# Plain float32 products in the latent attention's output projection and in the router, and expert weights in the split rings

**Profile.** How to read it: one execution, slowest core, us unless ns; L and a number is a source line. 1 busy time by engine, 2 the same in 40 slices (tenths; PEclk the granted TensorE clock), 3 DMA queues, 4 the chain that set the end, 5 groups by cost and what they waited for, 6 DMA issues and landing times.

```text
span 1236.2 us, 18363 instructions
## 1 busy us (share of the span) xinstructions
PE 1197.4 (97%) x7857; PEld 809.0 (65%) x7857; DVE 479.8 (39%) x710; ACT 450.0 (36%) x695; POOL 28.6 (2%) x49
## 2 busy tenths in 40 slices
PE   7999999999999999999999999989999998999998
PEld 6887888888877444435333543433688876888886
DVE  4686555545675410001000000002666664555542
ACT  6646435335685101000200100011675656434430
POOL 4000000000000000000000000010100000000000
PEclk9999999999999999999999999989999999999999
DMA  9745655544446999999999999999952350856430
GB/s 308 255 139 204 198 178 173 195 148 145 156 153 251 420 419 421 421 421 419 421 422 420 420 422 421 420 419 386 347 188 104 137 168 1 273 171 203 171 136 34
DMA packets 88018, 330.89 MB, mean 268 GB/s; under 512 B 5995, under 2 KB 13888, under 8 KB 64384
## 3 DMA queue, kind: packets, MB, share of 16 engines
q1 hardware_dynamic: 85040, 322.35, 68.4%
q0 software_dynamic: 2736, 7.27, 1.7%
q10 hardware_dynamic: 160, 0.07, 0.0%
HBM read 326.26 MB, written 3.41 MB: 267 GB/s over the span
## 4 chain that ended last, share of the span: by engine, by line
PE 91%; DVE 3%; ACT 3%; DMA 1%; issue 1%; SPq 0%; ACTq 0%; DVEq 0%
PE bank L1761 16%; PE bank L1763 16%; PE bank L1762 16%; PE bank L2113 13%; PE bank L2119 9%; PE bank L2172 7%; PE bank L2189 3%; PE bank L2095 2%; DMA raw_over_hi<-in_moe_w_down 1%; PE bank L1856 1%; DVE w_lo L416 1%; PE bank L2152 1%; PE bank L1873 1%; PE bank L1900 1%; PE bank L2209 1%
## 5 line engine op out<-in xcount | busy, mean ns | idle before, releaser
L416 DVE TENSOR_TENSOR w_lo<-raw,w_hi 128x2048 fp32r<-128x2048 f32 (+3 forms) x118 | 258.0, 2200 | 169.0 <-ACT w_hi L411 168.8
L411 ACT ACTIVATE w_hi<-raw 128x2048 fp32r<-128x2048 f32 (+3 forms) x118 | 216.3, 1843 | 165.1 <-PE bank L1763 160.3
L1761 PE MATMUL bank<-w_hi,xT_hi 128*128 128x512 f32 (+2 forms) x672 | 256.5, 382 | 3.0 <-issue 1.5
L1763 PE MATMUL bank<-w_hi,xT_lo 128*128 128x512 f32 (+2 forms) x672 | 253.4, 377 | 0.0
L1762 PE MATMUL bank<-w_lo,xT_hi 128*128 128x512 f32 (+2 forms) x672 | 253.1, 377 | 0.0
L1502 DVE TENSOR_TENSOR e_act<-bank,e_act 128x512 f32<-128x512 f32 x20 | 13.8, 692 | 345.1 <-PE bank L2113 188.7
L1761 PEld LDWEIGHTS bank<-w_hi,xT_hi 128*128 128x128 f32 x672 | 126.8, 189 | 27.0 <-issue 3.7
L1763 PEld LDWEIGHTS bank<-w_hi,xT_lo 128*128 128x128 f32 x672 | 126.7, 188 | 22.9
L1762 PEld LDWEIGHTS bank<-w_lo,xT_hi 128*128 128x128 f32 x672 | 126.9, 189 | 21.8
L895 ACT ACTIVATE eT<-bank 128x512 f32<-128x512 f32 x20 | 11.5, 596 | 157.3 <-PE bank L2152 157.3
L1761 PE MATMUL bank<-w_hi,ffn_hi 128*128 128x512 f32 x176 | 68.7, 390 | 0.0
(11 more groups left out here) (444 smaller groups left out, 1459.4 us busy)
## 6 DMA issues: line engine op xcount, KB each, us to landing
raw<-in_w_gate_up SPq DMA_DIRECT2D x22, 1024.0 KB, 5.2
raw<-in_moe_w_gate SPq DMA_DIRECT2D x15, 1024.0 KB, 23.2
raw_over_hi<-in_moe_w_gate SPq DMA_DIRECT2D x15, 1024.0 KB, 25.7
raw_over_lo<-in_moe_w_up SPq DMA_DIRECT2D x15, 1024.0 KB, 26.3
raw<-in_moe_w_down SPq DMA_DIRECT2D x14, 1024.0 KB, 19.9
raw_over_hi<-in_moe_w_down SPq DMA_DIRECT2D x14, 1024.0 KB, 23.3
raw_over_lo<-in_moe_w_down SPq DMA_DIRECT2D x14, 1024.0 KB, 23.2
raw_over_lo<-in_moe_w_gate SPq DMA_DIRECT2D x13, 1024.0 KB, 26.2
```

The source lines that it names most:

```text
L411: nc.scalar.activation(w_hi[:, slot, :n], raw[:, slot, :n], ACT.Copy).then_inc(stream.high, 1)
L416: nc.vector.tensor_tensor(w_lo[:, slot, :n], raw[:, slot, :n], w_hi[:, slot, :n].bitcast(F32), ALU.subtract).then_inc(stream.low, 1)
L1761: mm(dst, a_hi, b_hi, start=start, stop=False)
L1763: return mm(dst, a_lo, b_hi, start=False, stop=stop)
```

**Old kernel.**

| of the kernel before | |
|---|---|
| median of the runs | 1237.94 us |
| span of the profiled execution | 1236.2 us |
| PE (TensorE matmul) busy | 1197.4 us, 97% |
| DVE (VectorE), ACT (ScalarE) busy | 479.8 us, 450.0 us |
| the chain that ended last | PE 91%, DVE 3%, ACT 3%, DMA 1% |
| DMA, 390 to 400 us: share of the 16 engines, GB/s | 1.01, 428 |
| DMA, 700 to 800 us | 1.01, 421 |
| PE busy in the same 100 us, granted clock | 100.00 us, 1.00 |

**Task.**

```python
def mla_mixer(h, cos, sin, w_down, q_a_norm, kv_a_norm, w_uq, w_ukv, q_norm, k_norm, w_o):
    ...
    for blk in range(seq // Q_BLOCK):
        ...
        p = jax.nn.softmax(jnp.where(mask, scores, neg), axis=-1).astype(v.dtype)
        outs.append(jnp.einsum('bhqk,bkhd->bqhd', p, v[:, :end]))
    o = jnp.concatenate(outs, axis=1).reshape(bsz, seq, N_HEADS * V_HEAD_DIM)
    return o @ w_o

def moe_swiglu(h, router, w_gate, w_up, w_down):
    bsz, seq, d = h.shape
    ht = h.reshape(bsz * seq, d)
    probs = jax.nn.softmax((ht @ router).astype(jnp.float32), axis=-1)
    vals, idx = lax.top_k(probs, TOP_K)
    wts = vals / jnp.sum(vals, axis=-1, keepdims=True)
    gates = jnp.einsum('tk,tke->te', wts, jax.nn.one_hot(idx, N_EXPERTS, dtype=jnp.float32)).astype(h.dtype)
    out = jnp.zeros_like(ht)
    for e in range(N_EXPERTS):
        out = out + gates[:, e:e + 1] * swiglu(ht, w_gate[e], w_up[e], w_down[e])
    return out.reshape(bsz, seq, d)
```

**Modification.** The attention's value parts are kept as plain float32 in `xT_plain`, and the output projection multiplies them with `raw` directly. The pieces of that projection are no longer split. The normed input of the router is evicted once per block, two blocks by ScalarE and two by VectorE, and serves as the stationary side of plain products with 8 columns. The order of the 19 slots changes: the slots over the split rings come right behind the first two, and they, like one of the slots beside, wait only for the end of the up projections; the four slots over `raw` wait for one piece each of the output projection. The order of slots in the last expert changes with it.

```diff
-LAST_SLOTS = (*range(16, 19), *range(2, 16), *range(16, 19), 6, 7, 8, 9)
+BACK_SLOTS, SPLIT_SLOTS, XLO_SLOT, MORE_SLOTS, XHI_SLOT = (0, 1), range(2, 10), 10, (13, 14, 15), 18
+RAW_SLOTS = (11, 12, 16, 17)
+LAST_SLOTS = (16, 17, 18, *range(2, 16), 18, *range(2, 8))
...
-            elif n < 2:
+            elif slot in RAW_SLOTS:
+                nc.sync.wait_ge(W1.used, start_of["mla_out"] + RAW_SLOTS.index(slot) + 1)
+            elif slot in MORE_SLOTS:
+                nc.sync.wait_ge(sem("values_in_psum"), before("mla", "values_in_psum") + HEADS)
+            elif slot == XHI_SLOT:
+                nc.sync.wait_ge(sem("moe_product"), 1)
+            else:
                 nc.sync.wait_ge(W1.used, start_of["mla_uq"] + UQ_GROUPS)
-            elif n < 2 + RING:
-                nc.sync.wait_ge(W1.low, MOE0 + n - 2 - RING + 1)
-            elif n < 2 + 3 * RING:
-                nc.sync.wait_ge(W1.used, MOE0 - RING + (n - 2 - RING) // 2 + 1)
-            else:
-                nc.sync.wait_ge(sem("moe_product"), 1)
...
-                norm("moe", x, x_ready["moe"], GAIN_OF["moe"], xT_hi, sumsq, root)
+                table(ACT.Sqrt)
+                for b in (0, 2):
+                    act.wait_ge(sem("xT_turned"), before("moe", "xT_turned") + b + 1)
+                    for j in range(2):
+                        k = 2 * b + j
+                        ins = A_(xT_plain[:, k, :], bank[NORM_BANKS["moe"][b]][:, j * S:(j + 1) * S], ACT.Copy,
+                                 scale=g("norm_ffn1", k))
+                    ins.then_inc(sem("moe_xT_scalar"), 1)
+                act.wait_ge(sem(x_ready["moe"][1][0]), x_ready["moe"][1][1])
+                mean_square("moe", x, sumsq, root)
...
-                attention("mla", HEADS, [(0, P), (P, 3 * P)], opposite, turn,
-                          lambda h, o: (o[:, h, :], bank[1][:, :S]), split_out, 1)
+                attention("mla", HEADS, [(0, P), (P, 3 * P)], opposite, turn, None, None, 1)
...
-                dve.wait_ge(sem("moe_logits"), 1)
+                dve.wait_ge(sem("moe_product"), 1)
...
-                    ins = V.tensor_scalar(L[0][:, t, :], logits[:, t, :], rinv[:, t:t + 1], None, ALU.mult)
+                    ins = V.tensor_scalar(L[0][:, t, :], bank[t][:, S:S + E], rinv[:, t:t + 1], None, ALU.mult)
...
+            def plain_half(w, i, k0, half, start, stop):
+
+                slot = i % RING
+                pe.wait_ge(w.landed[slot], 16 * (i // RING + 1))
+                for k in range(2):
+                    for t in range(T):
+                        ins = mm(bank[OUT_BANKS[half][t]][:, :], xT_plain[:, k0 + k, t * P:(t + 1) * P],
+                                 raw[:, slot, k * D + half * HALF:k * D + (half + 1) * HALF],
+                                 start=(start and k == 0), stop=(stop and k == 1))
+                return ins
...
                 for k in range(KD):
-                    pe.wait_ge(sem("xT_low"), before("moe", "xT_low") + k // 2 + 1)
-                    ins = three(bank[0][:E, :S], router_hi[:, k, :], router_lo[:, k, :], xT_hi[:, k, :], xT_lo[:, k, :],
-                                k == 0, k == KD - 1)
+                    pe.wait_ge(sem("moe_xT_vector" if k // 2 % 2 else "moe_xT_scalar"), k // 4 + 1)
+                    for t in range(T):
+                        ins = mm(bank[t][:, S:S + E], xT_plain[:, k, t * P:(t + 1) * P], router[:, k, :], start=(k == 0),
+                                 stop=(k == KD - 1))
                 ins.then_inc(sem("moe_product"), 1)
+
+                keep_busy(2, 12)
                 pe.wait_ge(sem("moe_routed"), 1)
-                for t in range(T):
-                    ins = turn_(bank[0][:, S + t * E:S + (t + 1) * E], M["logitsT"][:, t * P:(t + 1) * P], ident[:E, :E])
-                ins.then_inc(sem("moe_logits"), 1)
```

More of the change, by code:

```diff
@@ L225, in build @@
             raw_beside = inner.enter_context(nc.sbuf_tensor("raw_beside", [P, 2, CHUNK], F32))
+        with ExitStack() as inner:
+            xT_plain = inner.enter_context(nc.sbuf_tensor("xT_plain", [P, KD, S], F32))
         xT_hi = sb("xT_hi", [P, KD, S], F32R)
@@ L238, in build @@
         router = sb("router", [P, KD, E])
-        router_hi = sb("router_hi", [P, KD, E], F32R)
-        router_lo = sb("router_lo", [P, KD, E], F32R)
+        sb("beside_router", [P, 2 * KD * E])
         forget_w = sb("forget_w", [P, KD, FOX_HEADS])
@@ L293, in build @@
                ahead_of=[P, T, E, E], least=[P, E, E], load=[P, 12, E],
-               raw_more=[P, EXPERT_RING - 16, CHUNK])
+               raw_more=[P, len(MORE_SLOTS), CHUNK])
         M["y"] = y_in_junk
@@ L345, in raw_slots, with ring_of @@
         def raw_slots():
[L347 to L351, removed]
+            views = {s: M["back"][:, 2 * s:2 * s + 2, :].rearrange("p a n -> p (a n)") for s in BACK_SLOTS}
+            for r in range(RING):
+                views[SPLIT_SLOTS[2 * r]] = over_hi[:, (MOE0 + r) % RING, :]
+                views[SPLIT_SLOTS[2 * r + 1]] = over_lo[:, (MOE0 + r) % RING, :]
+                views[RAW_SLOTS[r]] = raw[:, (MOE0 + r) % RING, :]
+            views[XHI_SLOT], views[XLO_SLOT] = raw_beside[:, 0, :], raw_beside[:, 1, :]
+            for j, s in enumerate(MORE_SLOTS):
+                views[s] = M["raw_more"][:, j, :]
+            return [views[s] for s in range(EXPERT_RING)]
+        def ring_of(slot):
+            return (MOE0 + RAW_SLOTS.index(slot)) % RING
         expert_raw = raw_slots()
-        expert_landed = back_landed + [W1.landed[(MOE0 + s) % RING] for s in range(RING)] + [
-            sem(f"expert_landed{s}") for s in range(6, EXPERT_RING)]
-        landings = [0, 0] + [len(range((MOE0 + s) % RING, MOE0, RING)) for s in range(RING)] + [0] * (EXPERT_RING - 6)
+        expert_landed = [back_landed[s] if s in BACK_SLOTS else W1.landed[ring_of(s)] if s in RAW_SLOTS
+                         else sem(f"expert_landed{s}") for s in range(EXPERT_RING)]
+        landings = [len(range(ring_of(s), MOE0, RING)) if s in RAW_SLOTS else 0 for s in range(EXPERT_RING)]
         slot_at, landing_at, owner_before, owners = [], [], [], [None] * EXPERT_RING
@@ L422, in build @@
         heads = {"mla": HEADS, "fox": FOX_HEADS, "mem": MEM_HEADS}
-        gives = {"xT_turned": (4, per_norm), "xT_high": (4, per_norm), "xT_low": (4, per_norm),
+        split_norm = {p: 1 for p in norm_parts if p != "moe"}
+        gives = {"xT_turned": (4, per_norm), "xT_high": (4, split_norm), "xT_low": (4, split_norm),
                  "squares": (T, per_norm), "root": (1, per_norm), "rinv": (1, per_norm),
@@ L429, in build @@
         gives |= {n: (1, heads) for n in ("scores_in_psum", "scores_ready", "exps_done", "probs_ready", "pT_turned", "pT",
-                                          "values_in_psum", "value_high", "value_low")}
+                                          "values_in_psum", "value_high")}
+        gives["value_low"] = 1, {p: n for p, n in heads.items() if p != "mla"}
         def conv_chunk(q):
@@ L450, in ahead @@
                     self.done += 1
-        ENDS1 = MOE0 if "moe" in parts else min(MOE0, start_of.get({"conv": "ffn1_up", "ffn1": "mla_down"}.get(parts[-1], ""), MOE0))
+        ENDS1 = start_of["mla_out"] if "moe" in parts else min(start_of["mla_out"], start_of.get({"conv": "ffn1_up", "ffn1": "mla_down"}.get(parts[-1], ""), MOE0))
+        LOADS1 = MOE0 if parts[-1] not in ("conv", "ffn1") else ENDS1
         ENDS2 = {"moe": 0, "fox": start_of["mem_q"], "mem": start_of["ffn2_up"]}.get(parts[-1], len(last))
@@ L504, in _ @@
                     .then_inc(sem(("loaded_x_left", "loaded_x_right")[half]), 16)
-            for i, (_, view, k, n) in enumerate(first[:min(ENDS1, MOE0)]):
+            for i, (_, view, k, n) in enumerate(first[:LOADS1]):
                 load(i, W1, view, k, n)
@@ L527, in _ @@
                     if i < RING:
-                        last_one = last_use([2 + (i - MOE0) % RING])
+                        last_one = last_use([RAW_SLOTS[(i - MOE0) % RING]])
                         sp.wait_ge(W1.used, MOE0 + last_one + 1 + over * (OVERS * EXPERT_CHUNKS))
@@ L594, in _ @@
                 pool.wait_ge(sem("moe_rows_stored"), 16 * E)
-                pool.wait_ge(W1.used, MOE0 + 1 + last_use([0, 1]))
+                pool.wait_ge(W1.used, MOE0 + 1 + last_use(BACK_SLOTS))
                 for choice in range(2):
@@ L865, in _ @@
                     .then_inc(sem("mla_qk_root"), 1)
-                def split_out(h):
-                    w1.ahead(start_of["mla_out"] + h // 2 - AHEAD)
                 attention("mla", HEADS, [(0, P), (P, 3 * P)], lambda t, h: M["q_scale"][:, 0, t, h:h + 1], turn,
-                          lambda h, o: (o[:, h, :], bank[1][:, :S]), split_out, 1)
-                w1.ahead(start_of["mla_out"] + 3)
+                          lambda h, o: (xT_plain[:, h, :], bank[1][:, :S]), None, 1)
             if "moe" in parts:
                 h_, rt, rc = M["h"], M["rt"], M["rc"]
```

(59 more changed lines are left out.)

**Outcome.** Run time went up by 0.7%.

The changed kernel takes 1246.9 us (median of 4 runs, 1245.09 to 1248.31) against 1237.8 us before: a ratio of 1.007 with a 95% interval of 1.0055 to 1.0085. It is slower by 9.1 us. The profiled execution spans 1244.1 us, 7.9 us more than the one of before (1236.2 us).

A forecast was written before the change was run, and what follows sets the result against it. The prediction took TensorE to bound the kernel around the change, with the experts also needing the weight stream. Terms of -7.7, -0.9 and -1.3 us summed to about -10 us, giving 1227.5 us, range 1222 to 1233 us.

The forecast's parts named there:

- -7.7: Output projection: eight halves fall from 22.1 us to 14.4 us, all on the chain, -7.7 us.
- about 0.43 to 0.46 us: Output projection: claimed time of one plain float32 product of 512 columns, from two of 256 columns read as 0.43 us.
- the way to a slower kernel: Attention and last weights: TensorE waits for the softmax chain between heads, last pieces land 4 us late; about 1242 us, slower 0.03.
- The second term: Router: the reciprocal root sets the ranking's start, about 399.6 us of the old clock instead of 400.55 us, -0.9 us.
- the early reciprocal root: Router: four evictions of 0.39 us leave ScalarE ahead of the mean square; the root still needs both squares.
- The third term: Weight stream: eleven expert pieces start near 341 us, removing most of the 1.5 us of small end waits; -1.3 in the sum.
- the 5.9 us gap ahead of the last expert: End of the experts: this gap names no transfer and was left standing.
- A start of the experts 8.6 us earlier: Expert stage: an 8.6 us earlier start would otherwise run into the weight stream; the lead lets it through.

**Why the prediction was wrong.**

The main cause is the price of a plain float32 product on TensorE. The prediction forecast 1227.5 us, faster, and the kernel became slower, 1246.9 us; its three terms, -7.7, -0.9 and -1.3 us, add up to 1228.0 us. It took the output projection's product of 512 columns at "about 0.43 to 0.46 us". Measured, half a piece of the projection, four such products, takes 3.49 us, or 0.87 us each; the three split products that one of them replaces take 0.69 us (2.76 us for four times three). Eight halves cost 5.8 us more by these rows instead of 7.7 us less (between the end of the up projections and the end of the output projection the traces differ by 5.3 us), and with the plain projection and the early weights but the old router the kernel took 1243.75 us against 1237.95 us.

The step that failed is a reading of the chain of waits. A line of the values' product, 256 columns, ended in "x2" with 0.43 us, and the prediction took it for two products. It was one: each plain float32 product leaves two records. The row of that line in the trace of before shows it (records, shortest, median and longest in ns, first and last start in us), since the kernel issues the product once for each of 8 heads:

```profile
L2056 PE MATMUL bank<-tmp,kv x16: 377/378/454, 351.7 to 385.2; 128*128 128x256 f32 x16
```

Sixteen records for eight products: 0.43 us is the price of 256 columns, and 512 cost twice that. The plain projection shows it again, with eight records for four products in the source. The Trainium skill, "FP8 and Floating Point Precision", section "TensorE Precision Notes", counts four passes through the array for a true float32 product; the trace agrees, 0.87 us against 0.23 us for one fp32r product of the same shape, a ratio of 3.8.

That the whole difference lies on the path was right: the experts begin later by the projection's loss and the router's. The loss did not come by the way to a slower kernel that the prediction named, TensorE waiting between the heads and the last weights landing late: from 360 to 380 us TensorE is busy for 19.91 of 20 us, 19.90 before, and the waits for weights at the end are the same. The work taken from ScalarE and VectorE, four pieces to split, bought nothing, because neither was the one waited for: from 370 to 390 us TensorE was busy for 20.00 of 20 us before the change.

The second term, the router, was forecast at 0.9 us faster and was 2.1 us slower: from the end of its turned input (the transposed tokens) to the pick of the tokens it is 8.96 us instead of 6.83 us, 1.1 us of it ahead of the ranking and 1.0 us behind the ranking's start. The step that held is the early reciprocal root, ready 3.1 us behind the turns as forecast. The step that failed is that it would set the start of the ranking. The router's narrow products (8 columns each) did, 5.2 us behind the turns. The granted clock fell from 1.00 to 0.50 while they ran and stayed there to about 411 us, so the filler products that keep TensorE busy and the ranking's own products behind them ran slow too. With one wide product (bf16, 256 columns) behind each group of four narrow records the clock stayed at 1.00 and the same way took 6.50 us, with more work on TensorE; with the split router put back it took 6.83 us. At the full clock four narrow records took 0.35 us, so all 32 would take about 2.8 us, an estimate from these rows, and the reciprocal root at 3.1 us would have come last. What the prediction left out here is the clock. The Trainium skill, "TensorE: Matmul & The Clock Gate", section "What's actually happening", has a clock of two levels that activity raises. The rows agree on the two levels. Here the fall came while TensorE's busy share was 1.00, and which property of the narrow products brings it on stays open.

The third term, 1.3 us from weights that land earlier, did not come. The waits for weights at the end were 1.5 us before and after, and with nine expert pieces requested near 380 us instead of 342 us the kernel took 1245.89 us, beside 1246.9 us. The lead also ends at the ring: the changed kernel has requested all 19 slots by 407.65 us and the next piece only at 419.14 us, when the first expert has used one, and from 412 to 414 us the DMA share is 0.00 (1.03 before the change). The forecast that the 5.9 us gap ahead of the last expert would stay was right (5.7 us). A start of the experts 8.6 us earlier, which the lead was to let through, never came about, so whether it would have needed the lead stays open.

Up to the start of the experts the traces account for 5.3 + 2.1 us of the loss, and their spans differ by 7.9 us. The medians are 9.1 us apart; by the interval of the ratio the loss lies between 6.8 and 10.5 us, so the rest is within the spread of the runs.

**What to carry to other kernels.**

Before a plain float32 product replaces a sum of three fp32r products, compare the two at the same shape: here 0.87 us against 0.69 us for 512 columns, so the plain form lost on a stretch where TensorE set the pace. Whether it pays where the splitting engines set the pace, no run here shows. Count the records of an instruction against the loop of the source before an "x2" becomes a price. A chain of very narrow products can cost the clock of what follows; the granted clock by windows shows it, and a few wide products between them can be cheaper than the fall (6.50 us against 8.96 us here).

**What the runs showed of the hardware that was not expected.**

The granted clock fell from 1.00 to 0.50 during the router's 32 records of 8 columns, with TensorE busy all the time. Four of them take 0.35 us at 1.00; all 32 took 5.06 us in the changed kernel. How far the fall reaches differs between runs: in the run with nine expert pieces requested near 380 us the clock was still 0.50 from 412 to 414 us, and the gather of 32 records behind the router took 5.23 us instead of 3.81 us. The load of the DMA does not decide over the fall: from 404 to 406 us its share was 0.18 in the changed kernel and 1.01 in the run with the nine pieces requested later, and the clock fell in both; with a wide product between the narrow ones it was 0.06, and the clock stayed at 1.00. Transfers at 419 GB/s beside the attention changed a half piece of the projection by nothing: 3.49 us with them and without.
